# Expert output rows of layer 1: six of eight pairs written to memory by indirect DMA and added in the last pair

### What is the reference?

```python
def hierarchical_moe(h, w_grp, w_exp, w1, w3, w2):
    t = h.reshape(b * n, d)                       # 256 tokens x 1024 in the kernel
    ...                                           # a group by argmax, then the top 2 of its 4 experts
    gate = jnp.sum(jax.nn.one_hot(expert, N_EXPERTS, dtype=jnp.float32) * e_w[..., None], axis=1)
    hg = jnp.einsum('td,edf->tef', t, w1)
    hu = jnp.einsum('td,edf->tef', t, w3)
    a = jax.nn.silu(hg) * hu * gate[..., None].astype(t.dtype)
    y = jnp.einsum('tef,efd->td', a, w2)
    return y.reshape(b, n, d)
```

### What does the change do?

In layer 1, pairs 0 to 5 (round 0) no longer scatter by matmul. Their slots get a row number (token + 256 x choice) and a gate by a small matmul with `pick`; the evictions into `ysel` multiply by the gate; GpSimd writes the 128 rows to `yrows` (512 x 1024 in memory) by an indirect DMA, ahead of the gather for the pair after next. `yrows` is set to zero before layer 1's experts. When the slot of a tile of pair 6 is free, `yrows` is read back into it, VectorE adds the two choices, and TensorE adds the turned sums into `psx` in pair 7.

```diff
+SENT = 6
+        LAST_FREE = ("w3", 1, 2 * SENT + 1)
+        back_rows = place(TILE[LAST_FREE]).rearrange("p (c g d) -> p c g d", c=2, g=2)
+        def is_sent(l, i, r):
+            return l == 1 and r == 0 and i < SENT
 # TensorE
+            def add_sent(g):
+                pe.wait_ge(y_zeroed, 2)
+                pe.wait_ge(y_summed, g + 1)
+                for m in range(DC):
+                    mm(psx[:, m, g * TG:(g + 1) * TG], back_rows[:, 0, g, m * P:(m + 1) * P], ident, False, True)
...
-                                last = nc.tensor.transpose(ps[:, 7, g * TG:(g + 1) * TG], pick_gate[:, g, :], ident)
+                                if is_sent(l, i, r):
+                                    last = mm(ps[:, 7, 0:4].rearrange("p (s u) -> p s u", s=2), pick[i % 2][:, g, :],
+                                              send[:, g, :, 2 * i:2 * i + 2], g == 0, g == 1)
+                                else:
+                                    last = nc.tensor.transpose(ps[:, 7, g * TG:(g + 1) * TG], pick_gate[:, g, :], ident)
...
                     pe.wait_ge(rows_in, 16 * (i + l * FETCHED + 1))
+                    pe.wait_ge(ysel_lo[0], n)
                     turn_rows(0)
+                elif r == 0 and l == 1:
+                    add_sent(0)
...
                     turn_rows(1)
+                elif r == 0 and l == 1:
+                    add_sent(1)
...
+                if is_sent(l, i, r):
+                    return
                 pe.wait_ge(y_zeroed, l + 1)
 # ScalarE (VectorE alike for the other half)
+                if is_sent(l, i, r):
+                    act.wait_ge(spread_ready[0], n + 1)
+                    nc.scalar.activation(ysel[:, 0:512], ps[:, 4, :], ACT.Identity,
+                                         scale=row_gate[:, 0:1]).then_inc(ysel_lo[r], 1)
 # GpSimd
+            def send_rows(i):
+                n = i + PAIRS
+                pool.wait_ge(ysel_lo[0], n + 1)
+                pool.wait_ge(ysel_hi[0], n + 1)
+                nc.gpsimd.indirect_dma_start(yrows, IndirectOffsetOnAxis(ap=sent_at[i % 2][:, 0:1], axis=0), ysel, None,
+                                             bounds_check=ROWS - 1, oob_is_err=False).then_inc(y_sent, 16)
...
-                for i in range(1, PAIRS):
+                for i in range(1, PAIRS + 1 if l else PAIRS):
+                    if l == 1 and 2 <= i < SENT + 2:
+                        send_rows(i - 2)
+                    if i == PAIRS:
+                        break
                     q = i - 1 + l * FETCHED
                     pool.wait_ge(at_ready, q + 1)
...
             fetch_rows(1)
+            used(pool, LAST_FREE)
+            pool.wait_ge(y_sent, 16 * SENT)
+            for g in range(2):
+                for c in range(2):
+                    a = c * NT + g * TG
+                    pool.dma_start(back_rows[:, c, g, :], yrows[a:a + TG, :]).then_inc(y_back[g], 16)
 # VectorE
+            def sum_sent(g):
+                dve.wait_ge(y_back[g], 32)
+                V.tensor_tensor(back_rows[:, 0, g, :], back_rows[:, 0, g, :], back_rows[:, 1, g, :],
+                                ALU.add).then_inc(y_summed, 1)
...
+                if l == 1 and r == 0 and i == PAIRS - 1:
+                    sum_sent(0)
                 dve.wait_ge(sil_ready[r], n + 1)
...
+                if l == 1 and r == 0 and i == PAIRS - 1:
+                    sum_sent(1)
                 dve.wait_ge(turn_done[r], n * 2 + 2)
```

More of the change, by code:

```diff
@@ L71 @@
 C_TOKEN = 1296 + P // QUAD
-C_W = C_TOKEN + 2
+C_ROW = C_TOKEN + 2
+C_W = C_ROW + 2
 NOWHERE = 2 * NT
 FETCHED = NE // 2 - 1
+ROWS = 2 * NT
+NO_ROW = 2 * ROWS
+SENT = 6
 V_NMIX, V_NFFN, V_FIN, V_CB1, V_DWB, V_LNG, V_LNB, V_CB2, V_PSC, V_CCTX, V_C = (
@@ L144, in backbone @@
              conv_ln_g, conv_ln_b, conv_w2, conv_b2, router_grp, router_exp, moe_w1, moe_w3, moe_w2,
-             final_g, shape_consts, hbuf, y_prompt, y_sample, state_k, state_v):
+             final_g, shape_consts, hbuf, yrows, y_prompt, y_sample, state_k, state_v):
     with ExitStack() as ctx:
@@ L245, in backbone @@
         row_at = sb("row_at", [P, 1], mybir.dt.int32)
+        zero = work[:, 6144 - NT:6144]
         eps = sb("eps", [P, 1])
@@ L252, in backbone @@
         rs = sb("rs", [P, 12, 2])
-        gate = sb("gate", [P, 2, NE + 2])
+        send = sb("send", [P, 2, 2, NE])
+        target, gate = send[:, :, 0, :], send[:, :, 1, :]
+        row_gate = sb("row_gate", [P, 1])
+        sent_at = [sb(f"sent_at{n}", [P, 1], mybir.dt.int32) for n in range(2)]
         slot = sb("slot", [P, 2, NE + 2])
@@ L268, in backbone @@
         token = cst[:, C_TOKEN:C_TOKEN + 2]
+        token_row = cst[:, C_ROW:C_ROW + 2]
         iota = cst[:, C_IOTA:C_IOTA + 2 * CAP]
@@ L351, in backbone @@
         h_stored = sem("h_stored")
+        zero_ready = sem("zero_ready")
+        s_zero = sem("s_zero")
+        y_sent = sem("y_sent")
+        y_back = [sem(f"y_back{g}") for g in range(2)]
+        y_summed = sem("y_summed")
         at_done = sem("at_done")
@@ L418, in backbone, with ysel_count @@
         LAST_IN = ("in", 0, 2)
+        LAST_FREE = ("w3", 1, 2 * SENT + 1)
+        back_rows = place(TILE[LAST_FREE]).rearrange("p (c g d) -> p c g d", c=2, g=2)
+        def is_sent(l, i, r):
+            return l == 1 and r == 0 and i < SENT
+        def ysel_count(l, i, r):
+            n = i + l * PAIRS
+            return 2 * n - (min(i, SENT) if l == 1 and r == 0 else 0)
         pe_at, act_at, dve_at = {}, {}, {}
@@ L729, in compact @@
                             for g in range(2):
-                                last = nc.tensor.transpose(ps[:, 7, g * TG:(g + 1) * TG], pick_gate[:, g, :], ident)
+                                if is_sent(l, i, r):
[3 more added lines that the diff above has]
+                                    last = nc.tensor.transpose(ps[:, 7, g * TG:(g + 1) * TG], pick_gate[:, g, :], ident)
                             last.then_inc(spread_done[r], 1)
                         if j == 2 and k == 4 and r == 0 and i + 2 < PAIRS:
+                            pe.wait_ge(ysel_hi[0], n)
                             locate(l, i + 2, ps[:, 5, 0:1])
@@ L777, in compact @@
                                       f == 0, f == FC - 1)
-                    last.then_inc(ysel_done[r], 1)
+                    if h == 0 or not is_sent(l, i, r):
+                        last.then_inc(ysel_done[r], 1)
+                    else:
+                        last.then_inc(tiles_used, 2)
+                if is_sent(l, i, r):
+                    return
                 pe.wait_ge(y_zeroed, l + 1)
@@ L786, in compact @@
                     if m == 0 and r == 0:
-                        pe.wait_ge(ysel_done[r], n * 2 + 2)
+                        pe.wait_ge(ysel_done[r], ysel_count(l, i, r) + 2)
                         pe.sem_inc(tiles_used, 2)
@@ L1134, in compact @@
                                      ACT.Copy).then_inc(hidT_lo[r], 1)
-                act.wait_ge(ysel_done[r], n * 2 + 1)
-                nc.scalar.activation(ysel[:, 0:512], ps[:, 4, :], ACT.Copy).then_inc(ysel_lo[r], 1)
+                act.wait_ge(ysel_done[r], ysel_count(l, i, r) + 1)
+                if l == 1:
+                    act.wait_ge(y_sent, 16 * min(i, SENT))
+                if is_sent(l, i, r):
+                    act.wait_ge(spread_ready[0], n + 1)
+                    nc.scalar.activation(ysel[:, 0:512], ps[:, 4, :], ACT.Identity,
+                                         scale=row_gate[:, 0:1]).then_inc(ysel_lo[r], 1)
+                else:
+                    nc.scalar.activation(ysel[:, 0:512], ps[:, 4, :], ACT.Copy).then_inc(ysel_lo[r], 1)
             def beyond(l, i):
@@ L1178, in moe_act @@
             def moe_act(l):
+                if l == 1:
+                    act.wait_ge(s_zero, 16)
                 for b in range(4):
@@ L1312, in _ @@
             nc.gpsimd.memset(eps[:, :], EPS)
-            nc.gpsimd.memset(gate[:, :, :], 0.0)
             nc.gpsimd.memset(slot[:, :, :], -1.0).then_inc(s_fill, 1)
@@ L1357, in _ @@
             last.then_inc(pads_ready, 1)
-            fetch_rows(1)
+            pool.wait_ge(round_done[0], PAIRS)
+            nc.gpsimd.memset(zero, 0.0).then_inc(zero_ready, 1)
+            pool.wait_ge(zero_ready, 1)
+            pool.dma_start(yrows.rearrange("(p k) (j n) -> p (k j) n", p=P, n=NT),
+                           zero.unsqueeze(1).to_broadcast([P, 4 * ROWS // P, NT])).then_inc(s_zero, 16)
+            pool.wait_ge(s_zero, 16)
+            fetch_rows(1)
+            used(pool, LAST_FREE)
[4 more added lines that the diff above has]
+                    pool.dma_start(back_rows[:, c, g, :], yrows[a:a + TG, :]).then_inc(y_back[g], 16)
         @block.vector
@@ L1547, in route @@
                 choose_pick(l, 1, 0, (picked[0], l * PAIRS + 2))
+                if l == 1:
+                    link(V.tensor_tensor(target.rearrange("p g (a e) -> p g a e", a=4), sel,
```

(36 more changed lines are left out.)

### Where does the old version spend its time?

One profiled execution on the slowest core, in us unless ns is written; L12 is line 12 of the kernel. 1 busy time (PEld: TensorE's weight loads), 2 busy tenths in 40 slices (PEclk: granted clock), 3 DMA queues, 4 the chain that ended last, 5 costly groups with the idle time before them and its releaser, 6 DMA issues.

```text
span 848.7 us, 10494 instructions
## 1 busy us (share of the span) xinstructions
PE 788.1 (93%) x4123; PEld 441.6 (52%) x4123; DVE 227.0 (27%) x631; ACT 163.3 (19%) x372; POOL 40.4 (5%) x63
## 2 busy tenths in 40 slices
PE   4699879999999999999799999999997989999996
PEld 4387448764344434443588757764344344344433
DVE  2301231431111111111699731431111111101105
ACT  2210331330100010001405852440100001000012
POOL 5022000010000000000000000010000000000000
PEclk9899989879999999999899999879998999999997
DMA  9997999869999999999905579769999309999901
GB/s 285 387 381 275 390 387 424 322 262 404 428 425 426 428 425 428 425 429 392 385 32 199 199 264 427 300 256 404 429 425 422 158 5 377 426 427 424 429 18 52
DMA packets 54724, 283.85 MB, mean 334 GB/s; under 512 B 3841, under 2 KB 5325, under 8 KB 42370
## 3 DMA queue, kind: packets, MB, share of 16 engines
q1 hardware_dynamic: 50800, 275.78, 80.8%
q0 software_dynamic: 3088, 6.15, 2.0%
q10 hardware_dynamic: 770, 1.05, 0.4%
HBM read 283.54 MB, written 3.28 MB: 338 GB/s over the span
## 4 chain that ended last, share of the span: by engine, by line
PE 85%; DMA 5%; DVE 5%; SPq 2%; issue 2%; ACT 1%; POOL 1%; DVEq 0%; POOLq 0%
PE ps L487 81%; DMA ring<-in_w_in_ab 2%; DMA ring<-in_w_ada 2%; DVE work L1618 2%; SPq L434 2%; PE ps L756 1%; PE ps L875 1%; PE ps L730 1%; PE ps L697 1%; DVE rstd L1387 1%; PE ps L635 0%; POOL work L1289 0%; DVE back L1804 0%; PE ps L994 0%; ACT back L1063 0%
## 5 line engine op out<-in xcount | busy, mean ns | idle before, releaser
L487 PE MATMUL ps<-ring,work 128*64 128x512 f32 x1088 | 307.4, 596 | 0.2
L487 PEld LDWEIGHTS ps<-ring,work 128*64 128x64 f32 x1088 | 93.0, 137 | 137.6 <-issue 137.5
L487 PE MATMUL ps<-back,ring 128*128 128x256 f32 x656 | 148.3, 389 | 7.4 <-ACT back L1063 3.8
L487 PEld LDWEIGHTS ps<-back,ring 128*128 128x128 f32 x656 | 126.7, 195 | 29.3 <-issue 6.4
L487 PE MATMUL ps<-bench,work 128*64 128x512 f32 x208 | 93.8, 597 | 1.7 <-DVE work L1597 1.7
L487 PE MATMUL ps<-spare,work 128*64 128x512 f32 x176 | 78.4, 595 | 0.0
L487 PE MATMUL ps<-back,work 128*64 128x512 f32 x160 | 72.1, 597 | 0.0
L487 PE MATMUL ps<-work 128*128 128x256 f32 x272 | 63.3, 386 | 0.0
L487 PEld LDWEIGHTS ps<-work 128*128 128x128 f32 x272 | 50.3, 190 | 19.9 <-issue 13.8
L1129 ACT ACTIVATE work<-ps 128x512 f32<-128x512 f32 x17 | 10.1, 597 | 217.9 <-PE ps L487 217.9
L1768 DVE SCALAR_TENSOR_TENSOR work<-work,dw 128x256 f32<-128x256 f32 x120 | 50.8, 482 | 1.0
(11 more groups left out here) (221 smaller groups left out, 615.9 us busy)
## 6 DMA issues: line engine op xcount, KB each, us to landing
ring<-in_moe_w SPq DMA_DIRECT2D x63, 2048.0 KB, 16.8
ring<-in_w_ada SPq DMA_DIRECT2D x22, 2048.0 KB, 17.0
bench<-in_moe_w SPq DMA_DIRECT2D x12, 2048.0 KB, 17.5
spare<-in_moe_w SPq DMA_DIRECT2D x11, 2048.0 KB, 18.9
back<-in_moe_w SPq DMA_DIRECT2D x10, 2048.0 KB, 16.3
ring<-in_conv_w SPq DMA_DIRECT2D x6, 2048.0 KB, 24.6
ring<-in_w_in_ab SPq DMA_DIRECT2D x2, 2048.0 KB, 20.0
ring<-in_w_out_ab SPq DMA_DIRECT2D x2, 2048.0 KB, 18.7
```

Source lines behind the costliest of these rows:

```text
L487: return nc.tensor.matmul(out, lhsT, rhs, start=start, stop=stop, skip_group_check=True)
```

### What were the times without the change?

| | before |
|---|---|
| median of 3 executions | 846.16 us |
| profiled execution, its own time | 850.46 us |
| span in its profile | 848.7 us |
| PE busy, of the span | 788.1 us, 93% |
| DVE, ACT, POOL busy | 227.0, 163.3, 40.4 us |
| moved by DMA, mean rate | 283.85 MB, 334 GB/s |
| mean granted TensorE clock | 0.954 |

### Did it help?

Slower: a run takes 0.98% more time than it did.

| | before | after |
|---|---|---|
| median | 848.74 us (4 runs) | 856.73 us (4 runs) |
| ratio to before, 95% interval | | 1.0098 [1.0054, 1.0142] |
| profiled execution, its own time | 850.46 us | 856.58 us |
| span in its profile | 848.7 us | 854.8 us |
| mean granted TensorE clock | 0.954 | 0.943 |

The kernel became slower by about 1%, 8.0 us in the medians; at a ratio of 1.0098 that is the border between the two outcomes called "within 1%" and "slower" in the prediction. In the two profiles the stretch that the change rebuilds, from the first second projection (w2) of layer 1 to its last scatter, grew from 249.6 us (581.93 to 831.50) to 259.4 us (578.05 to 837.45), so by 9.8 us. The profiled execution of after reached that stretch 3.9 us earlier.

What follows compares the result with a forecast made beforehand. The prediction took TensorE to bound layer 1's experts. Removing the scatter (22.3 us), less pair 7's additions (3.7 and about 3 us), gained near 16 us; waits on the gather lost 28 us: 857 us, range 831 to 870.

Steps and rivals of the forecast that it cites:

- within 1%: Outcome for the whole kernel's time: about the same as before, to within 1%; chance 0.2.
- slower: Outcome for the whole kernel's time: slower than before; chance 0.53.
- The scatter removed, 22.3 us: Layer 1, pairs 0 to 5: 16 matmul passes leave TensorE, 3.72 us a pair, 22.3 us gained, all on the path.
- The additions in pair 7, 3.7 us of matmuls and 3 us of sums and read-back: Pair 7 gains half-as-wide passes, 3.7 us, plus two sums and a late read-back, about 3 us; net gain near 16 us.
- The late issue: Gather waits for the second half's eviction; about 14 us to landing if nothing queues, against TensorE asking after about 14.6 us.
- The write first in the same queue, 7 to 8 us more: GpSimd's row write travels ahead of the gather in the same queue, adding some 7 to 8 us to its landing.
- Five waits of 5 to 6 us, 28 us: TensorE waits 5 to 6 us for gathered rows in five pairs, not the crowded one: 28 us lost.
- The sum: Whole kernel: 28 us lost against 16 gained, giving 857 us.
- The other side, 830 us: Rival: write and gather overlap in the queue, no wait appears, time falls to 830 us; chance of faster 0.27.

### Why was the prediction right?

The kernel became slower because GpSimd issued each row write ahead of the next gather in one queue: the gather landed 15 to 16 us after its issue in place of 11, TensorE waited 3.6 us for it in five pairs, 18.0 us in all, and ran at half clock behind each wait. With the gather issued ahead of the write, and still only after the eviction, the kernel took 840.16 us in place of 856.73 (849.07 before): the change without this order is faster than before, by about 1%.

The prediction had this mechanism, the write first in the queue and five waits of TensorE. That its number, 857 us, came so close to 856.73 is in part luck: waits taken 10 us too long stood against a clock that was left out, worth about 7 us, and the starting time of 846.16 us (three executions) was some 3 us low. Point by point:

- *The scatter removed, 22.3 us.* A pair got shorter by 3.63 us, nearly the 3.72 predicted, but only five of the six did. Pair 2 is the crowded one: its scatter had run while VectorE took the branch to the second round, so leaving it out saved next to nothing. From the start of pair 2's second projection to that of pair 3's it was 72.9 us before (637.83 to 710.72), and 72.8 us with the gather issued early and ahead of the write (630.13 to 702.96). The true gain was about 18 us.
- *The additions in pair 7, 3.7 us of matmuls and 3 us of sums and read-back.* The two adds took 2.0 us each, 4 us in all, and TensorE waited for neither the sums nor the read-back. The first add runs while VectorE forms pair 7's product, for which TensorE had waited 1.2 us before. From pair 6's second projection to the last scatter the time grew by 3.9 us (37.6 to 41.5), of which 0.8 us is the lower clock: the additions cost 3 us in place of 6.7. This and the previous miss cancel, and the net gain was 15 us where 16 had been predicted.
- *The late issue: a gather that leaves only after the eviction lands about 14 us after the second projection, and TensorE asks for it after 14.6.* It fits: the gather left 3.0 us after that projection, 11.1 us more make 14.1, and TensorE asked after 15.1. Late but first in the queue, the gather made TensorE wait in no pair.
- *The write first in the same queue, 7 to 8 us more.* The mechanism is right, the size is not: it cost about 4.6 us (15.7 against 11.1). With the write doubled, the second copy added another 4.4 us. The prediction had taken the whole difference between a gather in the full stream and one in an idle spell for the cost of its rows; the write and the gather behind it overlap in good part.
- *Five waits of 5 to 6 us, 28 us.* By the prediction's own terms, 14 and 7 to 8 against 14.6, they would have been 6 to 7 us each. There were five, and the write of the crowded pair cost none, as predicted; they were 3.6 us each, the 4.6 us of the write less 1.0 us to spare. What the prediction left out is the clock: behind a wait the granted clock was 0.50 for 3 to 6 us. The pairs with a wait took 28.7 to 30.4 us where one without took 24.32; the longest (606.78 to 637.18) has 3.7 us of wait and 2.4 us of slow matmuls. Over the stretch from the first second projection to the last scatter the clock made about 7 us: that stretch took 259.4 us here and 242.6 with the gather issued early and ahead of the write, and these 16.8 us, less the 18.0 us of waits, plus the 8.5 us that the latter kernel loses in its last pair, are 7.3.
- *The sum.* 25 us lost against 15 gained gives 10 us; the stretch grew by 9.8. The prediction's 28 against 16 on 846.16 us would be 858; it gave 857.
- *The other side, 830 us, if write and gather overlapped fully.* Without the waits the kernel stopped at 840 to 841 us. What the prediction did not see is that TensorE, then 17.5 us further on than before, meets the weight stream in pair 7: a wait of 0.84 us, one of 4.69 us for a weight tile ahead of w3 (it landed at 798.7 us, and the matmul started at 798.85), and 3 us lost to the lower clock. Nor did it give the row writes and the read-back a price as traffic: they put 2.95 MB more into that stream after the crowded pair, 6.9 us by estimate at 426 GB/s. How much of the 8.5 us is theirs is not shown.

The Trainium skill, DMA: Bandwidth & Descriptors, section "SWDGE vs HWDGE vs iDMA", says that GpSimd's transfers have a single queue. The trace agrees: all of them, the gathers, row writes, zeroing and read-back, stand in one row of the page, q0, which grew from 3088 to 5056 packets.

### What carries over to other kernels?

When a new transfer goes onto a queue that already carries one with a deadline, issue the one with the deadline first; exchanging two calls moved this kernel from 1% slower to 1% faster than before (856.73 and 840.16 us against 849). Read a transfer's time to landing while the other streams run, and compare it with when its rows are asked for, before anything is put ahead of it. And when work leaves the busiest engine, look at how far ahead the next limit is (here the weight stream, reached in the last pair), and how many bytes the change itself adds to it.

### What did the runs show of the hardware?

Of two indirect transfers of 128 rows, issued one after the other by GpSimd while the DMA engines moved about 425 GB/s in all, the first landed in about 11 us and the second in 14 to 16 us, whichever of the two was the read and whichever the write; behind two writes, a gather that TensorE waited for took 19.3 to 20.4 us. The Trainium skill, DMA: Bandwidth & Descriptors, section "Two DMAs through the same engine are not ordered", says that the descriptors of one queue of one DMA engine start in order but are pipelined. The runs fit that: each transfer ahead adds about 4.5 us, and not the 11 us that one takes by itself.

Five waits of TensorE of 3.1 to 3.8 us, each in the middle of dense matmuls, were each followed by 3 to 6 us at the lower clock (granted clock 0.50).
